# Expert weights in 2 MB chunks with four rows to a partition, and a reordered copy of x laid over the layer norm's vectors

## The chip, the cores and the metric

One core of a Trainium2 chip runs the whole program. The metric is device time in microseconds (us), the median of the runs; less is better.

## What is computed

A token block of 256 x 1024 in fp32 goes through a first block of two layers (a convolution mixer, then a gated linear recurrence), each followed by a layer norm, a mixture of experts and another layer norm; then through a second block of two layers with FFNs and attention, which the change doesn't touch. The expert part of the reference, cut to its core:

```
e_idx, gates = route(xf, w_router, b_router)      # top 2 of 4 experts in the best of 4 groups
def expert_block(args):
    xb, e = args
    hb = jax.nn.silu(xb @ w1[e]) * (xb @ w3[e])
    return hb @ w2[e]
...
x = layer_norm(ALPHA * x + m, ln1_g[layer], ln1_b[layer])
f = moe(x, w_router, b_router, moe_w1[layer], moe_w3[layer], moe_w2[layer])
x = layer_norm(ALPHA * x + f, ln2_g[layer], ln2_b[layer])
```

There are 16 experts in a layer. Each has three matrices of 1024 x 1024 fp32, so 12 MB an expert and 192 MB a layer. Every expert's weights are read once, whatever the routing.

## The kernel before

Each engine has its own program, and counting semaphores order them. In an expert stage these do the following.

SyncE (SP) loads the weights. A matrix comes in four chunks of 1 MB; the chunk of rows 256q to 256q+255 is laid out so that partition p holds the rows 256q+2p and 256q+2p+1, 8 KB that are contiguous in DRAM and in SBUF. A ring of 20 slots (`moe_ring`) holds the chunks in the order of use: six slots in the memory of the split buffers (`moe_split`), six of its own (`moe_own`), the six raw buffers of the projections (`raw`) and two over the transposed x (`moe_xt`). `MOE_FILL` is the order of the first 20 loads: raw, own, split, xt, each as soon as what lay there before is no longer needed (for the raw buffers `lo_ready`, the count of finished splits). After that, chunk m waits until chunk m - 20 is used (`moe_used`).

TensorE (PE) routes (transposes of x, logits, ranks), gathers the tokens of a pair of experts by matmuls with a selection matrix `picks` (`gather_pair`, L1895), and multiplies. `chunk` (L1911 inside `halves`) waits for the slot's landing, runs the chunk's two rows times two column halves, and counts `moe_used`. The profile has two records for each of these fp32 matmuls, so 8 records a chunk. Per expert: w1 into bank 0, w3 into bank 1, half of the next pair's gather, `turn_hidden` (L1926, the transpose of the hidden values), `turn_choice` (L1918, L1920), then w2 into bank 2. The scatter of the expert before (`add_expert`, L1904) stands after the first chunk of w1. As a chunk holds every second row of 256, the gather and `turn_hidden` read x and hid with a step of two elements (`every_second`).

ScalarE (ACT) copies the transposed x into `xT_hi` (L676), the logits into `logitsT` (L797) and applies Silu and the gate; VectorE (DVE) does the routing's arithmetic, the product of the hidden halves and its copy `heT`. GpSimd (POOL) does a quarter of each layer norm (L622, L624) and loads the vectors of the next one, `lng` and `lnb`, each broadcast to 128 partitions, on the software queue (`load_ln`, L582, L583), as soon as x is ready.

After the last expert come its scatter, the layer norm and the next projection or FFN, which wait for x. `raw_freed` says which expert chunk must be used before a raw buffer takes a projection's weights. `more_rounds` is for experts with more than 64 tokens, and doesn't run here.

## Time and profile before

| | us |
|---|---|
| median of 3 runs | 2420.2 |
| lowest and highest | 2419.14, 2425.11 |
| profiled execution, own time | 2426.17 |
| its span | 2424.5 |
| PE busy | 2205.9 |
| DVE busy | 935.3 |
| ACT busy | 716.7 |
| POOL busy | 71.4 |

The span is what the trace covers; the profiled execution's own time is 1.7 us longer, and 6.0 us over the median. Positions below are us from the start of the span. Expert stage 1 runs from about 179 to 620, stage 2 from about 787 to 1228. PE is the engine of the two kinds of instruction MATMUL and LDWEIGHTS (PEld). The ends of matmuls are modelled, so their starts are the better measure. SPq and POOLq stand for DMA issues of these engines; "[0.55 <-DMA x]" is an idle time and what ended it.

### The profile page before, as it was taken

The page shows a single profiled execution, that of the slowest core. Times are in us where ns is not written, and L with a number is a line of the kernel's source. Part 1 is how long each engine was busy: PE and PEld are TensorE (multiplying, and loading weights), DVE is VectorE, ACT ScalarE, POOL GpSimd, SP SyncE. Part 2 cuts the span into 40 slices and gives each one's busy share as a digit, 9 for nine tenths or more (in the row PEclk, how much of TensorE's full clock was granted, in tenths as well). Part 3 has the DMA queues.
Part 4 walks back from the last instruction along what each step waited for, and adds up shares of the span by engine and source line. Part 5 has one row for each costly group of instructions (what it writes and reads, how often), then busy time and mean ns, then how long its engine had stood idle before and what let it go on. Part 6 is the DMA issues. An engine that isn't in the chain of part 4 may idle for free.

```text
span 2424.5 us, 29444 instructions
## 1 busy us (share of the span) xinstructions
PE 2205.9 (91%) x12373; PEld 1535.5 (63%) x12373; DVE 935.3 (39%) x1251; ACT 716.7 (30%) x924; POOL 71.4 (3%) x78
## 2 busy tenths in 40 slices
PE   8869999998765999999869999789999999888999
PEld 6553433333554343333359988669998998767998
DVE  4740000000575000000055457645555456754554
ACT  3621000000362000000033344444344335444332
POOL 2000000000000000000010002000000000100000
PEclk9979999999887999999989999899999999988999
DMA  7189999999618999999975545135554555404551
GB/s 257 44 346 412 421 421 420 421 421 421 253 69 347 398 421 420 421 421 421 421 251 191 178 158 157 43 106 182 184 190 157 184 176 163 133 1 137 193 177 66
DMA packets 194684, 618.47 MB, mean 255 GB/s; under 512 B 10377, under 2 KB 119057, under 8 KB 145425
## 3 DMA queue, kind: packets, MB, share of 16 engines
q1 hardware_dynamic: 192432, 612.01, 66.4%
q0 software_dynamic: 2144, 4.94, 0.8%
q8 instruction: 78, 1.28, 0.2%
q14 instruction: 30, 0.24, 0.0%
HBM read 615.86 MB, written 1.05 MB: 254 GB/s over the span
## 4 chain that ended last, share of the span: by engine, by line
PE 72%; DMA 14%; DVE 8%; ACT 3%; DVEq 2%; issue 1%; SPq 0%; ACTq 0%
PE W L1911 18%; PE W L2073 7%; PE W L2075 7%; PE W L2074 7%; DMA raw<-in_moe_w 5%; DMA moe_split<-in_moe_w 5%; DMA moe_own<-in_moe_w 4%; PE acc L1797 4%; PE acc L1796 4%; PE acc L1800 4%; PE W L1743 4%; PE W L1744 4%; PE W L1745 4%; PE W L1895 2%; PE acc L1904 2%
## 5 line engine op out<-in xcount | busy, mean ns | idle before, releaser
L1053 DVE TENSOR_TENSOR w_lo<-raw,w_hi 128x2048 fp32r<-128x2048 f32 (+2 forms) x216 | 462.2, 2143 | 440.7 <-ACT w_hi L670 439.6
L670 ACT ACTIVATE w_hi<-raw 128x2048 fp32r<-128x2048 f32 (+2 forms) x216 | 382.3, 1772 | 547.9 <-PE W L2075 303.8
L2073 PE MATMUL W<-xT_hi,w_hi 128*128 128x256 f32 x1408 | 399.3, 284 | 1.6 <-DVE xT_lo L1085 1.6
L2075 PE MATMUL W<-xT_hi,w_lo 128*128 128x256 f32 x1408 | 398.1, 283 | 0.0
L2074 PE MATMUL W<-xT_lo,w_hi 128*128 128x256 f32 x1408 | 398.1, 283 | 0.0
L1319 DVE TENSOR_TENSOR hid<-W,hid 128x512 f32<-128x512 f32 x32 | 22.1, 692 | 742.4 <-PE W L1911 742.4
L2073 PEld LDWEIGHTS W<-xT_hi,w_hi 128*128 128x128 f32 x1408 | 269.7, 192 | 3.9 <-issue 2.0
L2074 PEld LDWEIGHTS W<-xT_lo,w_hi 128*128 128x128 f32 x1408 | 269.8, 192 | 1.7
L2075 PEld LDWEIGHTS W<-xT_hi,w_lo 128*128 128x128 f32 x1408 | 269.8, 192 | 0.0
L1911 PE MATMUL W<-moe_split,xe 128*64 128x512 f32 x672 | 153.9, 597 | 10.8 <-DMA moe_split<-in_moe_w 9.3
L1743 PE MATMUL W<-w_hi,xT_hi 128*128 128x474 f32 (+1 forms) x400 | 154.6, 387 | 6.8 <-DVE w_lo L1053 4.8
L1744 PE MATMUL W<-w_lo,xT_hi 128*128 128x474 f32 (+1 forms) x400 | 154.7, 387 | 0.0
L1745 PE MATMUL W<-w_hi,xT_lo 128*128 128x474 f32 (+1 forms) x400 | 154.2, 385 | 0.0
L1911 PE MATMUL W<-moe_own,xe 128*64 128x512 f32 x608 | 138.8, 597 | 9.2 <-DMA moe_own<-in_moe_w 9.0
L1796 PE MATMUL acc<-w_hi,hT_hi 128*128 128x512 f32 x352 | 138.8, 394 | 1.5 <-DVEq L1477 1.5
L1797 PE MATMUL acc<-w_lo,hT_hi 128*128 128x512 f32 x352 | 139.5, 396 | 0.0
L1911 PE MATMUL W<-raw,xe 128*64 128x512 f32 x576 | 132.1, 597 | 7.3 <-DMA raw<-in_moe_w 7.2
L1911 PEld LDWEIGHTS W<-moe_split,xe 128*64 128x64 f32 x672 | 45.4, 136 | 114.4 <-issue 88.4
L1800 PE MATMUL acc<-w_hi,hT_lo 128*128 128x512 f32 x352 | 110.6, 395 | 0.0
L1911 PEld LDWEIGHTS W<-moe_own,xe 128*64 128x64 f32 x608 | 41.3, 137 | 103.5 <-issue 76.1
L803 ACT ACTIVATE xe<-W 128x512 f32<-128x512 f32 x32 | 19.1, 597 | 283.3 <-PE W L1895 283.3
L1911 PEld LDWEIGHTS W<-raw,xe 128*64 128x64 f32 x576 | 39.0, 136 | 96.9 <-issue 77.5
(363 smaller groups left out, 2691.0 us busy)
## 6 DMA issues: line engine op xcount, KB each, us to landing
moe_own<-in_moe_w SPq DMA_DIRECT2D x120, 1024.0 KB, 26.4
moe_split<-in_moe_w SPq DMA_DIRECT2D x120, 1024.0 KB, 26.6
raw<-in_moe_w SPq DMA_DIRECT2D x108, 1024.0 KB, 26.4
raw<-in_ffn_w_gate SPq DMA_DIRECT2D x44, 1024.0 KB, 5.3
raw<-in_ffn_w_up SPq DMA_DIRECT2D x44, 1024.0 KB, 5.3
raw<-in_ffn_w_down SPq DMA_DIRECT2D x44, 1024.0 KB, 4.9
moe_xt<-in_moe_w SPq DMA_DIRECT2D x36, 1024.0 KB, 26.4
raw<-in_w_in SPq DMA_DIRECT2D x32, 948.0 KB, 4.9
```

What stands on the lines that cost most here:

```text
L670: s.activation(w_hi[split_slot(c)][:, 0:cols], raw[slot_of(c)][:, 0:cols], ACT.Copy).then_inc(hi_ready, 1)
L1053: v.tensor_tensor(w_lo[split_slot(c)][:, 0:cols], raw[slot_of(c)][:, 0:cols], w_hi[split_slot(c)][:, 0:cols].bitcast(F32), ALU.subtract).t ...
L1743: t.matmul(out, a_hi, b_hi, start=first, stop=False)
L1744: t.matmul(out, a_hi, b_lo, start=False, stop=False)
L1745: return t.matmul(out, a_lo, b_hi, start=False, stop=last)
L1796: t.matmul(acc[:, 2 * b + n, :], a_hi(k)[:, tok], hi[:, cols], start=st, stop=False)
L1797: t.matmul(acc[:, 2 * b + n, :], a_hi(k)[:, tok], lo[:, cols], start=False, stop=False)
L1800: last = t.matmul(acc[:, 2 * b + n, :], a_lo(k)[:, tok], hi[:, cols], start=False, stop=sp_)
L1911: last = t.matmul(W[CAP * n:CAP * (n + 1), bank, :], stationary[:, kc, :], weights[:, at0 + 512 * n:at0 + 512 * (n + 1)], start=(kc == 0), ...
L2073: t.matmul(out, hi, xT_hi[:, kc, :], start=(kc == 0), stop=False)
L2074: t.matmul(out, hi, xT_lo[:, kc, :], start=False, stop=False)
L2075: return t.matmul(out, lo, xT_hi[:, kc, :], start=False, stop=(kc == KC - 1))
```

## The change

A chunk becomes 2 MB: 512 rows of a matrix, four consecutive ones to a partition, so that a partition's run is 16 KB. A matrix is two chunks, an expert six, a layer 96. The ring has ten slots of 2 MB in the same memory: three over the split buffers, three of its own, three over pairs of raw buffers and one over the transposed x. In the first fill a slot over two raw buffers waits until both are free, and everything that counts chunks counts in the new unit.

Token columns are now taken with a step of four. For the gather, ACT writes `xp`, a copy of x in the order in which the gather reads it, once for each layer between the transposes and the logits; the gather then reads `xp` without a step, and PE waits for it once for each layer. `turn_hidden` reads hid with a step of four (`every_fourth`). `xp` takes 8 KB a partition, exactly the place of `lng` and `lnb`, so POOL loads the second layer norm's vectors of each layer only when the layer's last gather is done (`me["ga"]`).

```diff
+MOE_ROWS = 4
+MOE_Q = KC // MOE_ROWS
+MOE_CHUNKS = 3 * MOE_Q
-MOE_OWN = 6
+MOE_OWN = 3
...
+        xp = nc.alloc_sbuf_tensor_at("xp", [P, TB, D], F32, offset=region)
         lng = at("lng", [P, D])
         lnb = at("lnb", [P, D])
...
+        moe_ring = over("moe_split", SPLIT_SLOTS, split_base) + own + over("moe_raw", RAW_SLOTS // 2, raw_base) + over("moe_xt", 1, xt_base)
...
-            slot = MOE_RAW_AT + i
+            slot = MOE_RAW_AT + i // 2
...
-                    dst = moe_ring[slot][:].rearrange("p (k n) -> p k n", k=2)
-                    src = A[("moe_w1", "moe_w3", "moe_w2")[i]][layer, e, 256 * q:256 * (q + 1), :].rearrange("(p k) n -> p k n", k=2)
+                    dst = moe_ring[slot][:].rearrange("p (k n) -> p k n", k=MOE_ROWS)
+                    src = A[("moe_w1", "moe_w3", "moe_w2")[i]][layer, e, MOE_ROWS * P * q:MOE_ROWS * P * (q + 1), :].rearrange("(p k) n -> p k n", k=MOE_ROWS)
                     sp.dma_start(dst, src).then_inc(moe_landed[slot], 16)
...
-                        sp.wait_ge(lo_ready, c_end - (c_end - 1 - i) % RAW_SLOTS)
+                        sp.wait_ge(lo_ready, max(c_end - (c_end - 1 - i) % RAW_SLOTS for i in (2 * (m - MOE_RAW_AT), 2 * (m - MOE_RAW_AT) + 1)))
...
                     pool.wait_ge(x_ready, i + 2)
+                    if i % 2 == 0:
+                        pool.wait_ge(me["ga"], NE * (i // 2 + 1))
                     load_ln(i + 1)
...
                 transposed(N(1 + 2 * layer))
+                act.wait_ge(x_ready, 2 + 2 * layer)
+                for b in range(TB):
+                    last = s.activation(xp[:, b].rearrange("q (h k p) -> q h k p", h=MOE_Q, k=MOE_ROWS),
+                                        x[:, b].rearrange("q (h p k) -> q h k p", h=MOE_Q, k=MOE_ROWS), ACT.Copy)
+                last.then_inc(me["xp"], 1)
                 act.wait_ge(rt["logitsT"], i + 1)
...
-                        last = t.matmul(W[:, bank, j * P:(j + 1) * P].rearrange("p (a t) -> p a t", a=2), every_second(x[:, b], kc),
+                        last = t.matmul(W[:, bank, j * P:(j + 1) * P].rearrange("p (a t) -> p a t", a=2), xp[:, b, kc * P:(kc + 1) * P],
...
-                    last = t.transpose(W[:, 0, k * P:(k + 1) * P], every_second(hid, k), ident[:])
+                    last = t.transpose(W[:, 0, k * P:(k + 1) * P], every_fourth(hid, k), ident[:])
...
                 pe.wait_ge(me["pick"], NE * layer + 2)
+                pe.wait_ge(me["xp"], layer + 1)
...
-                    for k in range(2):
-                        last = halves(bank, stationary, 2 * q + k, moe_ring[m % MOE_SLOTS], k * D)
+                    for k in range(MOE_ROWS):
+                        last = halves(bank, stationary, MOE_ROWS * q + k, moe_ring[m % MOE_SLOTS], k * D)
                     return last.then_inc(moe_used, 1)
```

SyncE at the end of the first fill of layer 0, before: the last split slots, the two xt slots, and the first refills, which wait for `moe_used`. The number behind a name is that of the buffer.

```order
36 L471 DMA moe_split_147<-in_moe_w 128x2048 [waits used]
37 L471 DMA moe_split_148<-in_moe_w 128x2048 [waits used]
38 L471 DMA moe_xt_149<-in_moe_w 128x2048 [waits rt_logitsT]
39 L471 DMA moe_xt_150<-in_moe_w 128x2048 [waits rt_logitsT]
40 L471 DMA moe_split_143<-in_moe_w 128x2048 [waits moe_used]
41 L471 DMA moe_split_144<-in_moe_w 128x2048 [waits moe_used]
42 L471 DMA moe_split_145<-in_moe_w 128x2048 [waits moe_used]
43 L471 DMA moe_split_146<-in_moe_w 128x2048 [waits moe_used]
```

The same place now:

```order
27 L476 DMA moe_split_142<-in_moe_w 128x4096 [waits used]
28 L476 DMA moe_split_143<-in_moe_w 128x4096 [waits used]
29 L476 DMA moe_xt_147<-in_moe_w 128x4096 [waits rt_logitsT]
30 L476 DMA moe_split_141<-in_moe_w 128x4096 [waits moe_used]
31 L476 DMA moe_split_142<-in_moe_w 128x4096 [waits moe_used]
32 L476 DMA moe_split_143<-in_moe_w 128x4096 [waits moe_used]
33 L476 DMA moe_own_138<-in_moe_w 128x4096 [waits moe_used]
34 L476 DMA moe_own_139<-in_moe_w 128x4096 [waits moe_used]
```

There is one issue where there were two, and each refill waits for a chunk of twice the size.

ACT between the layer norm and the softmax of layer 0's routing, before:

```order
110 L718 ACTIVATE x<-x,nmr,rstd 128x1024 [waits ln_rs]
111 L676 ACTIVATE xT_hi<-W 128x512 [waits xt_ps] x4
112 L797 ACTIVATE logitsT<-W 16x256 [waits rt_logitsT]
113 L799 ACT_TABLE_LOAD
114 L799 ACTIVATE prob<-prob 128x32 [waits rt_max]
```

and now:

```order
110 L724 ACTIVATE x<-x,nmr,rstd 128x1024 [waits ln_rs]
111 L682 ACTIVATE xT_hi<-W 128x512 [waits xt_ps] x4
112 L804 ACTIVATE xp<-x 128x1024 [waits x_ready]
113 L804 ACTIVATE xp<-x 128x1024
114 L808 ACTIVATE logitsT<-W 16x256 [waits rt_logitsT]
115 L810 ACT_TABLE_LOAD
```

The two copies of x stand between the copies of the transposed x and that of the logits.

POOL from its part of the first layer norm on, before:

```order
38 L622 TENSOR_TENSOR x<-x,lng 128x512 [waits ln_in,ln_x1a]
39 L624 TENSOR_TENSOR x<-x,lnb 128x512
40 L582 DMA lng<-in_ln_g 128x1024 [waits x_ready]
41 L583 DMA lnb<-in_ln_b 128x1024
42 L622 TENSOR_TENSOR x<-x,lng 128x512 [waits ln_in,ln_x1a]
43 L624 TENSOR_TENSOR x<-x,lnb 128x512
44 L582 DMA lng<-in_ln_g 128x1024 [waits x_ready]
```

and now:

```order
38 L626 TENSOR_TENSOR x<-x,lng 128x512 [waits ln_in,ln_x1a]
39 L628 TENSOR_TENSOR x<-x,lnb 128x512
40 L586 DMA lng<-in_ln_g 128x1024 [waits me_ga,x_ready]
41 L587 DMA lnb<-in_ln_b 128x1024
42 L626 TENSOR_TENSOR x<-x,lng 128x512 [waits ln_in,ln_x1a]
43 L628 TENSOR_TENSOR x<-x,lnb 128x512
44 L586 DMA lng<-in_ln_g 128x1024 [waits x_ready]
```

The two loads stand where they stood, but the first of them waits for the gathers (`me_ga`) too; the next pair of loads is as before.

## Rows read from the trace of the kernel before

**Rows 1.** The page: slices of the span (DMA share, GB/s), and all packets.

```profile
DMA  7189999999618999999975545135554555404551
GB/s 257 44 346 412 421 421 420 421 421 421 253 69 347 398 421 420 421 421 421 421 251 191 178 158 157 43 106 182 184 190 157 184 176 163 133 1 137 193 177 66
DMA packets 194684, 618.47 MB, mean 255 GB/s; under 512 B 10377, under 2 KB 119057, under 8 KB 145425
```

**Rows 2.** Busy time of the engines by stretch, then clock, DMA share, GB/s.

```profile
179.00:443.00 264.00, 261.46 (x1308) 105.54 (x1308) 19.20 (x49) 29.16 (x57) 0.00 (x0) 1.00 1.00 414
443.00:620.00 177.00, 158.31 (x742) 56.00 (x740) 9.08 (x16) 14.31 (x29) 0.00 (x0) 1.00 1.01 419
```

**Rows 3.** Timeline of PE, late in stage 1 and early in stage 2: start, us, what.

```profile
451.22 1.94 PE L1911 MATMUL W<-moe_split,xe 128*64 128x512 f32 x8 [0.55 <-DMA moe_split<-in_moe_w]
453.70 1.94 PE L1911 MATMUL W<-moe_own,xe 128*64 128x512 f32 x8 [0.54 <-DMA moe_own<-in_moe_w]
...
517.78 2.15 PE L1895 MATMUL W<-picks,x 128*128 128x128 f32 x16
...
547.60 2.15 PE L1895 MATMUL W<-picks,x 128*128 128x128 f32 x16
...
853.56 2.15 PE L1895 MATMUL W<-picks,x 128*128 128x128 f32 x16
...
879.78 2.15 PE L1895 MATMUL W<-picks,x 128*128 128x128 f32 x16
```

**Rows 4.** Timeline of SyncE: the first refills of layer 0.

```profile
181.27 8.91 SPq L471 DMA_DIRECT2D moe_split<-in_moe_w  x6
```

**Rows 5.** DMA in 170 to 190 us: GB/s in 40 slices of 0.5 us.

```profile
GB/s 344 475 426 410 475 344 442 442 393 475 360 442 459 360 475 311 115 66 33 16 0 0 0 0 131 147 279 442 360 475 426 328 410 344 410 377 377 410 377 459
```

**Rows 6.** Timeline of PE: first two experts of layer 0, and its end.

```profile
179.29 10.52 PE L1911 MATMUL W<-moe_split,xe 128*64 128x512 f32 x48 [0.69 <-ACT xe L803]
...
196.58 7.09 PE L1911 MATMUL W<-moe_own,heT 128*64 128x512 f32 x32 [0.23 <-DVE heT L1321]
203.50 1.89 PE L1911 MATMUL W<-raw,xe 128*64 128x512 f32 x8
...
615.38 1.94 PE L1911 MATMUL W<-moe_own,heT 128*64 128x512 f32 x8 [0.35 <-DMA moe_own<-in_moe_w]
...
618.26 1.99 PE L1904 MATMUL acc<-hid,pickT 64*128 64x512 f32 x8 [0.94 <-ACT hid L821]
```

**Rows 7.** DMA in 300 to 400 us, steady loading of 8 KB packets.

```profile
GB/s 419 419 419 423 423 416 419 419 419 423 423 419 419 429 419 423 419 416 423 419 423 419 423 419 419 419 426 416 423 423 419 419 423 423 426 419 423 416 419 419
DMA packets 5773, 42.08 MB, mean 421 GB/s; under 512 B 641, under 2 KB 641, under 8 KB 641
```

**Rows 8.** DMA in 617 to 627 us, a burst of 2 KB packets (odd_w_in).

```profile
DMA packets 1914, 3.82 MB, mean 382 GB/s; under 512 B 54, under 2 KB 54, under 8 KB 1913
```

**Rows 9.** DMA in 154 to 170 us: the software queue (packets, MB, share).

```profile
q0 software_dynamic: 288, 1.05, 16.4%
```

**Rows 10.** Timeline of POOL: the load of the vectors for layer norm 2.

```profile
154.11 0.60 POOL L582 DMA_DIRECT2D lng<-in_ln_g  x1 [2.08 <-DVEq L1137]
```

**Rows 11.** Timeline of ACT: layer norm and routing of layer 0.

```profile
146.53 1.24 ACT L718 ACTIVATE x<-x,nmr,rstd 128x1024 f32<-128x1024 f32 x1 [0.50 <-DVEq L1118]
154.59 2.07 ACT L676 ACTIVATE xT_hi<-W 128x512 fp32r<-128x512 f32 x4 [6.81 <-PE W L1702]
161.30 0.37 ACT L797 ACTIVATE logitsT<-W 16x256 f32<-16x256 f32 x1 [4.65 <-PE W L1745]
```

**Rows 12.** Weight loads of turn_hidden and turn_choice: ns min/median/max.

```profile
L1926 PEld LDWEIGHTS W<-ident,hid x128: 194/206/219, 195.0 to 1216.1; 128*128 128x128 f32 x128
...
L1918 PEld LDWEIGHTS W<-ident,picks x64: 140/147/152, 195.5 to 1216.3; 128*128 128x128 f32 x64
```

**Rows 13.** The page's DMA queues: instruction fetch (packets, MB, share).

```profile
q8 instruction: 78, 1.28, 0.2%
```

More of the change, by code:

```diff
@@ L260, in build_program, with over @@
         count_max = at("count_max", [P, 1])
[L261 to L265 removed]
+        own = [at(f"moe_own{i}", [P, MOE_ROWS * D]) for i in range(MOE_OWN)]
+        def over(name, n, offset):
+            return [nc.alloc_sbuf_tensor_at(f"{name}{i}", [P, MOE_ROWS * D], F32, offset=offset + i * MOE_ROWS * D * 4) for i in range(n)]
+        moe_ring = over("moe_split", SPLIT_SLOTS, split_base) + own + over("moe_raw", RAW_SLOTS // 2, raw_base) + over("moe_xt", 1, xt_base)
         ov_raw = own[0][:, 0:D]
@@ L1973, in experts @@
                     tokens = xe[e // 2 % 2][:, :, CAP * (e % 2):CAP * (e % 2 + 1)]
-                    for q in range(4):
+                    for q in range(MOE_Q):
                         chunk(m + q, 0, tokens, q)
@@ L1977, in experts @@
                             add_expert(e - 1)
-                    for q in range(4):
-                        chunk(m + 4 + q, 1, tokens, q)
+                    for q in range(MOE_Q):
+                        chunk(m + MOE_Q + q, 1, tokens, q)
                     if e + 2 < NE:
@@ L1988, in experts @@
                     pe.wait_ge(me["hT"], one)
-                    for q in range(4):
-                        chunk(m + 8 + q, 2, heT, q)
+                    for q in range(MOE_Q):
+                        chunk(m + 2 * MOE_Q + q, 2, heT, q)
                 add_expert(NE - 1)
```

32 lines of the change are left out of this document (13 added, 19 removed).

## The prediction

> **What bounds the kernel now.** I read the slices of the page first, then the stretches of the two expert stages, then TensorE's timeline inside them and SyncE's list of DMA issues. In the page's slices the DMA engines are full and move 398 to 421 GB/s in two blocks, slices 4 to 10 and 14 to 20 [rows 1]: the two expert stages, whose weights (2 layers x 192 chunks of 1.049 MB, 402.7 MB) are two thirds of the page's 618.47 MB [rows 1]. PE reads busy there as well, so the slices alone don't settle who waits. The stretches do: in both halves of a stage DMA stays full, while PE's busy share falls from 99% (261.46 of 264.00 us) to 89% (158.31 of 177.00 us) [rows 2].
>
> With full slots one expert takes PE 879.78 - 853.56 = 26.22 us; late in the stage it takes 547.60 - 517.78 = 29.82 us [rows 3]. Twelve chunks of 1 MB at 421 GB/s, 2.491 us each, are 29.9 us, so the late pace is that of the transfers. The crossover is at 451.22 us, where PE first waits 0.55 us for a chunk, and then again for the next, 2.48 us later [rows 3]. The ring's 20 MB hide the deficit of 3.7 us an expert for ten experts. Since PE is the faster, each freed slot is taken at once and the transfers never stop: **the end of a stage is the first refill, plus 172 MB of transfers behind it, plus what PE does after the last landing.** In layer 0 the refill is issued at 181.27 us [rows 4] and the last chunk started at 615.38 us on a wait for DMA [rows 6]: 434 us, against 172 x 2.491 = 428.4 us. Layer 1 repeats this. Before the first refill the ring is full and the DMA engines idle for about 4 us [rows 5]; whatever is loaded before that point is free.
>
> **Packet cost.** The steady stretch of 100 us has 5773 packets for 42.08 MB, 641 of them short: each 1 MB DMA gives every engine 8 packets of 8 KB and one short one, at 421 GB/s [rows 7]. In a burst of 2 KB packets (32 and one short per engine and MB) the rate is 382 GB/s, 2.745 us per MB [rows 8]. So 24 packets cost 0.254 us, 10.6 ns each. The change makes 16 KB runs, thus 4 packets and half a short one per MB: 4.5 fewer. By that slope this saves 48 ns per MB, 8.2 us over 172 MB. The lower bound is zero or less, since no row shows an expert packet of 16 KB; the 2 KB burst may owe part of its slowness to the DRAM side, and what is then lost per byte doesn't shrink. I take 4.5 us, a little above the middle, because the short packets do halve. Per layer: **-4.5 us (0 to -8.2).**
>
> **First refill.** The first slot is free after 8 more matmul records. 32 records take 7.09 us and 8 take 1.89 us [rows 6], so 8 more are 1.73 us; nothing loads meanwhile, the ring being full. **+1.7 us.** The initial fill still ends before PE needs it: it is all but over by 178.5 us [rows 5], ahead of the first expert matmuls at 179.29 us [rows 6], and though three of the raw chunks now wait for their partner's split, the vectors' 1 MB leaves that fill.
>
> **Last chunk.** After the last landing PE multiplies 2 MB instead of 1: **+1.7 us.** Before, the scatter starts 618.26 - 615.38 = 2.88 us after the landing [rows 6]; now about 4.6.
>
> **The two vectors.** lng and lnb were issued by POOL at 154.11 us, in the free fill [rows 10]. xp now lies over them, so POOL waits for the stage's last gather, at 547.60 us [rows 3], where DMA has been the bound for 100 us. Their 288 packets hold 16.4% of 16 us, 2.6 us of all engines [rows 9], which the expert stream loses: **+2.5 us.** Behind the waiting POOL stands only its part of the next layer norm, over 60 us later, so nobody waits for POOL. The loads after the second layer norm (i = 1) don't move.
>
> **Copies of x.** ACT gets two 128x1024 copies between xT_hi, over by 156.7 us, and logitsT at 161.30 us, idle for 4.65 us [rows 11]. An activation of that size takes 1.24 us [rows 11], together 2.5 us: hidden. At twice that for the strided read, 5.0 us, 0.3 us of each layer would show. PE's new wait for xp is long over when the picks are ready. The gather reads xp without a stride, at best a few tenths less in the prologue. Both 0.
>
> **turn_hidden** reads hid with a step of four. Its weight loads at a step of two take 206 ns against 147 ns for picks without one [rows 12]. Were each of four 200 ns dearer, that is 0.8 us an expert, and an expert in the DMA-bound half has 29.82 - 26.22 = 3.6 us to spare; in the first half it only moves the crossover. What shows is part of one expert's tail, 0.1 us or so. Here a rule speaks against the change. The Trainium skill, "SBUF — State Buffer", section "Door 1: The DMA port swizzle", says that lines are 16 bytes and that each access to a new line pays; a step of four fp32 hits a new one every time. No row of before has that step. By it the price is real but falls into PE's spare time, and the sum stays.
>
> **The sum.** Per layer -4.5 + 1.7 + 1.7 + 2.5 + 0.1 = +1.5 us; two layers +3 us. Against the profiled execution's own time of 2426.2 us (span 2424.5) that is 2429; against the median of 2420.2 us, 6 us lower than the profiled run, it is 2423. The FFN and mixer stages are not touched, since the chunks of one layer still end in the same slots and the raw buffers come free at the same point of the stage.
>
> **Rivals.** A measurement of this kernel tells 0.3%, 7.3 us, from no change: 2412.9 to 2427.5.
> (a) Forecast: packets save about half the slope, 2423 us. Chance 0.50.
> (b) The full slope: 5.9 fixed cost - 8.2, times two, is -4.6 us: 2416 (costs here and below: 1.7 + 1.7 + 2.5). For it: both rates are steady. Chance 0.15.
> (c) The packets' cost vanishes altogether: 9 packets x 10.6 ns = 95 ns per MB, 16.4 us a layer, net -21 us: 2399. Against it: half the packets remain. The likelier form takes some 70 ns, 12 us a layer, 2408. It becomes "faster" from 55 ns per MB. Chance 0.10. The Trainium skill, "DMA: Bandwidth & Descriptors", section "Where 436 GB/s comes from", puts the ceiling at 435.2 GB/s; by it 1 MB takes 2.409 us, an estimate of 82 ns saved, and the sum would be -16 us, 2404. In the steady 100 us no slice of 2.5 us is above 429 [rows 7].
> (d) The other side: 16 KB packets run worse than two of 8 KB, for instance because the sixteen engines now read 64 KB apart. At 1% less rate a layer loses 4.3 us more, 5.9 + 4.3 times two is +20 us: 2441. It decides from the point where the saving is under 2.3 us a layer. For it: the only 16 KB packets of before, the 78 of instruction fetch, hold 0.2% of 16 engines, about 1.0 us each [rows 13], three times an 8 KB packet; against it, they are lone packets queued among others. Chance 0.12.
> (e) The change doesn't do what it says: runs of 16 KB are sent as two packets of 8 KB. Only half a short packet per MB goes, 0.5 x 10.6 ns x 172 = 0.9 us. Then 5.9 - 0.9 = 5.0, times two, +10 us: 2430. Chance 0.08.
> (f) PE becomes the bound: the strided load and the clock. Waits of 1.4 us in place of 0.55 us could drop the clock, which stays at 1.00 in the DMA-bound half now [rows 2]. PE would need over 3.6 us an expert more; at 5 us, six experts a layer lose 1.4 us each, +17 us: 2440. Chance 0.05.
>
> **The numbers.** Likeliest 2423. The range must leave out at most 2 in 10: from 2407 (inside the likelier form of c) to 2438 (d up to 0.7% less rate), which takes in a, b, e and about half of c and d. Faster by over 0.3%: c, a part of b's spread and the upper end of a, together 0.17. Slower: d, e, f and the lower end of a, 0.26. Within 0.3%: 0.57.
>
> **What would show it.** In the profile after: 48 packets of 16 KB per expert and engine in place of 96 of 8 KB, so half the packets in a steady 100 us (5773 to some 2900), with the rate in it: 425 GB/s for (a), 429 for (b), 432 and up for (c), under 421 for (d); packets unchanged near 5450 for (e). SyncE's first refill 3.7 us after PE's first chunk instead of 2.0. The scatter 4.6 us after the last landing. POOL's issues of lng near 548 us with the software queue's 288 packets there. turn_hidden's weight loads over 206 ns. The clock at 1.00 throughout. The prediction is wrong if the last landing is not where the stream's rate puts it, that is if PE or a gap in the stream sets it.

## Result, and the profile after

| | before | after |
|---|---|---|
| median, us | 2419.96 (12 runs, 2417.12 to 2426.66) | 2416.6 (12 runs, 2415.37 to 2418.4) |
| profiled execution's own time (span), us | 2426.2 (2424.5) | 2416.76 (2415.0) |
| ratio after / before | | 0.9983, 95% interval 0.9975 to 0.9991 |

The change makes the kernel 0.17% faster, 3 to 4 us. Forecast were 2423 us, 3 us slower, with a range of 2407 to 2438: the time lies in the range, on the other side of zero, and within the 0.3% called no change.

The page of the changed kernel, beside [rows 1]: the same bytes in fewer packets, and the slices of the expert stages at 426 to 429 GB/s where 420 to 421 stood.

```profile
GB/s 258 27 348 411 427 427 426 429 427 427 245 53 348 381 428 428 427 428 428 426 257 178 190 147 165 51 102 175 180 191 157 183 180 168 133 13 140 192 178 66
DMA packets 167035, 618.45 MB, mean 256 GB/s; under 512 B 7305, under 2 KB 115985, under 8 KB 142353
```

The DMA view of 300 to 400 us, beside [rows 7]:

```profile
DMA packets 2936, 42.71 MB, mean 427 GB/s; under 512 B 328, under 2 KB 328, under 8 KB 328
```

2936 packets for 42.71 MB, half of the 5773 before, so a run of 16 KB is one packet. At 427 GB/s 1 MB takes 2.456 us, before 2.491.

The timelines of SyncE's queue, of PE and of POOL in layer 0's expert stage (start, us, engine, line, tile, count, idle time before and its releaser), beside [rows 3, 4, 6]:

```profile
178.50 10.52 PE L1922 MATMUL W<-moe_split,xe 128*64 128x512 f32 x48 [0.69 <-ACT xe L814]
...
182.20 7.19 SPq L476 DMA_DIRECT2D moe_split<-in_moe_w  x3
...
546.44 0.60 POOL L586 DMA_DIRECT2D lng<-in_ln_g  x1 [394.88 <-PE W L1906]
...
596.61 3.65 PE L1922 MATMUL W<-moe_split,xe 128*64 128x512 f32 x16 [0.55 <-DMA moe_split<-in_moe_w]
601.50 3.65 PE L1922 MATMUL W<-moe_own,xe 128*64 128x512 f32 x16 [1.24 <-DMA moe_own<-in_moe_w]
...
611.35 3.65 PE L1922 MATMUL W<-moe_own,heT 128*64 128x512 f32 x16 [0.22 <-DMA moe_own<-in_moe_w]
615.94 1.99 PE L1915 MATMUL acc<-hid,pickT 64*128 64x512 f32 x8 [0.94 <-ACT hid L832]
```

The first refill comes 3.70 us after PE's first chunk (before 1.98), POOL issues lng at 546.44 us, the last chunk starts at 611.35 us, on DMA, and the scatter 4.59 us behind it (before 2.88). A ledger of both stages, in us, each time a difference of two starts in the timeline (layer 1 is read in the same way as layer 0, whose lines are shown):

| layer 0 / layer 1 | before | after |
|---|---|---|
| PE's first chunk to first refill | 1.98 / 1.97 | 3.70 / 3.69 |
| first refill to last chunk's start | 434.11 / 433.84 | 429.15 / 429.56 |
| last chunk's start to the scatter | 2.88 / 2.87 | 4.59 / 4.59 |
| PE's first chunk to the scatter | 438.97 / 438.68 | 437.44 / 437.84 |

A stage is 1.5 and 0.8 us shorter, 2.4 us together. The profiled spans differ by 9.5 us: 0.8 us ahead of the first chunk (179.29 to 178.50 us), 2.4 us in the two stages, and 7.7 us behind the last one, less 1.3 us between the stages, where the changed kernel took longer (170.31 us from scatter to first chunk, before 168.98 us). The difference behind the last stage shows in the view of stretches at one place, in before and in after (stretch, us, busy time and count of PE, PEld, DVE, ACT, POOL, then granted clock, DMA share, GB/s):

```profile
2140.00:2240.00 100.00, 87.22 (x498) 75.00 (x498) 51.69 (x119) 42.23 (x102) 0.00 (x0) 0.83 0.23 74
```

```profile
2140.00:2240.00 100.00, 88.08 (x562) 76.35 (x560) 56.63 (x122) 44.56 (x97) 0.00 (x0) 0.91 0.30 96
```

This code isn't touched by the change. The granted clock is 0.83 in one and 0.91 in the other, and PE, busy for 87% and 88%, gets through 498 matmuls instead of 562. From layer 1's scatter to the end of the span it is 1198.6 us before (2424.5 - 1225.92) and 1190.9 us after. The section at the end comes back to this; that before's profiled execution is 6 us over its median fits it. So only the 2.4 us in the stages are traced to the change; what the medians differ by beyond that isn't.

ACT's timeline in front of the stage, beside [rows 11]:

```profile
154.12 2.06 ACT L682 ACTIVATE xT_hi<-W 128x512 fp32r<-128x512 f32 x4 [6.82 <-PE W L1713]
156.04 4.01 ACT L804 ACTIVATE xp<-x 128x1024 f32<-128x1024 f32 x2
160.64 0.37 ACT L808 ACTIVATE logitsT<-W 16x256 f32<-16x256 f32 x1 [0.59 <-PE W L1756]
```

The copies of x take 2.0 us each, not 1.24 us; they fit with 0.59 us left of the 4.65 us that were idle. Two groups of PE's weight loads in the DMA-bound half of after (count, busy us, mean ns):

```profile
L1906 PEld LDWEIGHTS W<-picks,xp 128*128 128x128 f32 x64 | 7.4, 191 | 3.2 <-issue 3.2
...
L1937 PEld LDWEIGHTS W<-ident,hid 128*128 128x128 f32 x24 | 3.4, 208 | 3.4 <-DVE hid L1330 3.4
```

turn_hidden's loads (L1937) take 208 ns at a step of four, and 206 ns at a step of two [rows 12]: nothing. The gather's (L1906), now without a step, take 191 ns.

### The profile page after: what moved, and what is told of

Its sections match the earlier page's. It is cut to its first block, busy times and chain, and to the rows that moved or that the text cites. A ratio compares the mean times of both kernels' runs of the same rounds, so it can differ in the third digit from the quotient of the medians.

```text
span 2415.0 us, 29260 instructions
## 1 busy us (share of the span) xinstructions
PE 2189.3 (91%) x12373; PEld 1530.1 (63%) x12373; DVE 935.1 (39%) x1251; ACT 724.6 (30%) x928; POOL 69.8 (3%) x78
## 4 chain that ended last, share of the span: by engine, by line
PE 71%; DMA 15%; DVE 8%; ACT 3%; DVEq 2%; issue 1%; ACTq 0%
PE W L1922 17%; DMA moe_own<-in_moe_w 15%; PE W L2085 7%; PE W L2087 7%; PE W L2086 7%; PE acc L1808 4%; PE acc L1807 4%; PE acc L1811 4%; PE W L1754 4%; PE W L1755 4%; PE W L1756 4%; PE W L1906 2%; PE acc L1915 1%; DVE w_lo L1064 1%; PE W L1744 1%
## 5 line engine op out<-in xcount | busy, mean ns | idle before, releaser
L1922 PE MATMUL W<-moe_raw,xe 128*64 128x512 f32 x576 | 129.2, 595 | 9.7 <-DMA moe_raw<-in_moe_w 9.7
L1922 PEld LDWEIGHTS W<-moe_raw,xe 128*64 128x64 f32 x576 | 40.8, 137 | 95.3 <-issue 82.2
```

What stands on the lines that cost most here:

```text
L1922: last = t.matmul(W[CAP * n:CAP * (n + 1), bank, :], stationary[:, kc, :], weights[:, at0 + 512 * n:at0 + 512 * (n + 1)], start=(kc == 0), ...
```

## Experiments

Twelve kernels in three groups. Each ratio is against the kernel before on the same chip at the same time (its medians there: 2419.9, 2420.7 and 2419.5 us); the changed kernel's is 0.9983. Where a few us are argued on, the ledger above, taken from each run's trace, tells more than the medians: the whole kernel's times spread over up to 15 us, while a stage's differ by some tenths of a microsecond to 2.3 us between the two layers of one run. A difference under 1 us in one stage is therefore weak evidence.

### What each part of the change costs

**Without the copy of x.** The gather reads x with a step of four, and the vectors are loaded early again. In the changed kernel:

```
-        xp = nc.alloc_sbuf_tensor_at("xp", [P, TB, D], F32, offset=region)
...
-                    if i % 2 == 0:
-                        pool.wait_ge(me["ga"], NE * (i // 2 + 1))
...
-                act.wait_ge(x_ready, 2 + 2 * layer)
-                for b in range(TB):
-                    last = s.activation(xp[:, b].rearrange(...
-                last.then_inc(me["xp"], 1)
...
-                        last = t.matmul(W[:, bank, ...], xp[:, b, kc * P:(kc + 1) * P],
+                        last = t.matmul(W[:, bank, ...], every_fourth(x[:, b], kc),
```

> The changed kernel without the copy xp: the gather reads x with a step of four, ACT copies nothing, and POOL loads the vectors of layer norm 2 as early as before the change. Theory: the stream of expert weights sets the end of a stage, so the two vectors' 1 MB late in the stage costs 2.6 us a layer, and the strided weight loads of PE lie in its spare time (turn_hidden's went from 206 to 209 ns when its step went from two to four). Expected: the changed kernel's 2416.6 less 5, 2411.5 us, ratio to before 0.9965; the last expert chunk of layer 0 lands 2.6 us sooner after the first refill (426.5 us in place of 429.2). Rival, the line rule: a step of four on x makes each of the gather's weight loads much dearer, the prologue's 32 records grow from 6.15 to 9 us or more and the start of the stage moves by 3 us a layer; then the ratio stays at 0.9983 or above.

Measured: 2431.0 us, ratio 1.0047 (1.0033 to 1.0061), 20 us off. Groups of PE's weight loads in 224 to 443 us, and PE's timeline:

```profile
L1898 PEld LDWEIGHTS W<-picks,x 128*128 128x128 f32 x128 | 30.5, 328 | 6.5 <-issue 6.5
```

```profile
224.74 4.00 PE L1898 MATMUL W<-picks,x 128*128 128x128 f32 x16
...
252.81 4.00 PE L1898 MATMUL W<-picks,x 128*128 128x128 f32 x16
...
617.25 7.09 PE L1914 MATMUL W<-moe_own,heT 128*64 128x512 f32 x32 [0.22 <-DVE heT L1324]
```

With the step of four a weight load of the gather takes 328 ns instead of 191 ns, 16 matmuls of it 4.00 us instead of 2.05 us. An expert takes PE 252.81 - 224.74 = 28.07 us instead of 26.13 us. The stream needs 12 x 2.456 = 29.5 us for one, so it is still the slower of the two, but by only 1.4 us an expert, and in sixteen experts this doesn't eat the 20 MB (49 us) that the ring holds at the start: PE never waits for a transfer, and PE sets the end. From its first chunk to the scatter it is 444.19 and 442.50 us, 6.8 and 4.7 us more than in the changed kernel. 1.7 us of the first come from the clock, which was granted at 0.55 in 181 to 184.5 us: the first 48 matmuls take 12.22 us instead of 10.52. The gather ahead of each stage takes 7.73 us instead of 6.15 and 5.99. The copy of x isn't there for a few tenths of a microsecond in the prologue, as the prediction had it; it keeps PE from setting the end of the stage.

**The same with both ends in halves.** The first refill and the last chunk of each stage as two DMAs of 1 MB.

```
+                    if m == MOE_SLOTS:
+                        sp.wait_ge(half_used, layer + 1)
+                    sp.dma_start(dst[:, 0:2], src[:, 0:2]).then_inc(moe_half, 16)
+                    if m == MOE_SLOTS:
+                        sp.wait_ge(moe_used, MOE_LAYER * layer + 1)
+                    sp.dma_start(dst[:, 2:4], src[:, 2:4]).then_inc(moe_landed[slot], 16)
```

> As the kernel without xp, and in each layer two of the 96 chunks come as two DMAs of 1 MB (rows 0, 1 and rows 2, 3 of each partition): the first refill, whose first half is issued when PE is half through chunk 0, and the last chunk, whose first half PE can use while the second still loads. Theory: the coarser chunk costs 1.7 us at the first refill and 1.7 us after the last landing, so this gives 3.4 us a layer back, less 0.1 us for the shorter packets: 2405 us, ratio 0.9937, refill issued 2.0 us after PE's first chunk and the scatter 2.9 us after the last landing. Rival: the fill and the end are covered elsewhere (the layer norm waits for something else, the refill's lateness is made up by a fuller queue): the time stays at 2411.5, ratio 0.9965.

Measured: 2429.8 us, ratio 1.0047 (1.0033 to 1.0061), the same as without halves. It says nothing on the ends, since PE sets the end of this kernel, and confirms that reading: from PE's first chunk to the scatter it is 442.50 and 442.48 us, layer 1's value of the run above, whenever the transfers come.

**Only the late vectors, in the kernel before.**

```
                     pool.wait_ge(x_ready, i + 2)
+                    if i % 2 == 0:
+                        pool.wait_ge(me["ga"], NE * (i // 2 + 1))
                     load_ln(i + 1)
```

> The kernel before, with nothing changed but POOL's wait for the last gather ahead of the loads for layer norm 2. Theory: 1.05 MB are moved from a fill that ends early into a stream that is the bound, 2.6 us a layer: 2420 + 5 = 2425 us, ratio 1.0021, the last chunk of layer 0 lands 436.7 us after the first refill in place of 434.1. Rival: the software queue's packets fit between those of the other queue, or the fill's end is late too, and nothing changes: 2420, ratio 1.000, 434.1 us.

Measured: 2425.0 us, ratio 1.0018 (1.0006 to 1.0029). Its timelines:

```profile
181.65 7.19 SPq L471 DMA_DIRECT2D moe_split<-in_moe_w  x5
...
618.10 1.94 PE L1913 MATMUL W<-moe_own,heT 128*64 128x512 f32 x8 [0.41 <-DMA moe_own<-in_moe_w]
```

From the first refill to the last chunk 436.45 us, 2.3 us more than 434.11; in layer 1 436.87 us, 3.0 us more than 433.84. The vectors do cost the stream their own bytes.

**2 MB DMAs with two runs of 8 KB in a partition.** The size of the change without its packets. The copy of x and `turn_hidden` follow the new order of rows, with a step of two.

```
-  dst = moe_ring[slot][:].rearrange("p (k n) -> p k n", k=MOE_ROWS)
-  src = ...rearrange("(p k) n -> p k n", k=MOE_ROWS)
+  dst = moe_ring[slot][:].rearrange("p (h k n) -> p h k n", h=2, k=2)
+  src = ...rearrange("(h p k) n -> p h k n", h=2, k=2)
```

> The changed kernel with 2 MB chunks whose partitions hold two runs of 8 KB in place of one of 16 KB (two blocks of 256 rows; xp, the hidden values' transpose and the rest follow). Theory: the rate comes from the run's length, 10 ns per packet, and the short packets count for little: the steady rate falls back from 427 to about 422 GB/s, each layer is 6.5 us longer than in the changed kernel, 2430 us, ratio 1.004. Rival: it comes from the number of DMAs (half the issues and short packets): the rate stays near 427 and the time at 2417, ratio 0.998.

Measured: 2431.5 us, ratio 1.0054 (1.0039 to 1.0069). DMA in 300 to 400 us:

```profile
DMA packets 5453, 42.08 MB, mean 421 GB/s; under 512 B 320, under 2 KB 320, under 8 KB 320
```

421 GB/s, the rate of before, with half the DMAs and half the short packets. From first refill (183.85 us) to last chunk (619.47 us) it is 435.6 us; without the vectors' 2.3 us that is 433.3 us, 0.8 us under before. In layer 1 it is 435.95 us, without 2.2 us 433.7 us, 0.1 us under before. What the change wins comes from the length of the run, as the theory of this run had it; fewer DMAs and short packets are worth 0.8 us a stage at most.

**4 KB runs in the kernel before**, to see how a packet's cost goes with its length. As a chunk's rows now go to the partitions one after the other, the gather and `turn_hidden` read without a step here.

```
-  src = ...[layer, e, 256 * q:256 * (q + 1), :].rearrange("(p k) n -> p k n", k=2)
+  src = ...[layer, e, 256 * q:256 * (q + 1), :].rearrange("(k p) n -> p k n", k=2)
```

> The kernel before (1 MB DMAs) with each partition's two rows taken 128 rows apart, so that its runs are 4 KB instead of 8 KB long. Theory (each packet costs about the same, whatever its length: 10.6 ns between 2 KB and 8 KB packets, about 9 ns between 8 KB and 16 KB ones): 8 more packets per engine and MB, 72 to 85 ns per MB: 407 to 409 GB/s and some 10700 packets in the steady 100 us, 12.4 to 14.6 us a stage over 172 MB, 2445 to 2449 us, ratio to the kernel before 1.010 to 1.012. Rival (a cost that only very short runs have, and 16 KB runs gained by something else): 4 KB is like 8 KB, 421 GB/s, 2420 us.

Measured: 2441.1 us, ratio 1.0106 (1.0081 to 1.0131).

```profile
DMA packets 10587, 40.88 MB, mean 409 GB/s; under 512 B 621, under 2 KB 621, under 8 KB 10581
```

```profile
613.26 1.94 PE L1910 MATMUL W<-moe_own,xe 128*64 128x512 f32 x8 [0.61 <-DMA moe_own<-in_moe_w]
615.82 1.94 PE L1910 MATMUL W<-moe_own,xe 128*64 128x512 f32 x8 [0.62 <-DMA moe_own<-in_moe_w]
```

PE, waiting for each chunk, shows the spacing of landings more finely than the rate does: 2.56 us per MB here. In the kernel before it is 2.485 us (below), in the changed one (601.50 - 596.61) / 2 = 2.445 us. With the 2.745 us of the 2 KB burst [rows 8], which is a rate over 10 us of another tensor and thus the roughest of the four, this makes a series:

```profile
600.43 1.94 PE L1911 MATMUL W<-moe_split,xe 128*64 128x512 f32 x8 [0.55 <-DMA moe_split<-in_moe_w]
602.91 1.94 PE L1911 MATMUL W<-moe_own,xe 128*64 128x512 f32 x8 [0.55 <-DMA moe_own<-in_moe_w]
605.40 1.94 PE L1911 MATMUL W<-moe_own,xe 128*64 128x512 f32 x8 [0.55 <-DMA moe_own<-in_moe_w]
```


| run | packets per engine and MB | us per MB | ns per packet saved by the next step |
|---|---|---|---|
| 2 KB | 33 | 2.745 | 11.6 (0.185 us / 16) |
| 4 KB | 17 | 2.56 | 9.4 (0.075 us / 8) |
| 8 KB | 9 | 2.485 | 8.9 (0.040 us / 4.5) |
| 16 KB | 4.5 | 2.445 | |

The whole stage says the same: from first refill to last chunk it is 445.63 and 446.14 us with 4 KB runs, 11.5 and 12.3 us more than before, which is 8.4 and 8.9 ns for each of the eight packets. From 4 KB up a packet costs about 9 ns beside its bytes, whatever its length; the slope of 10.6 ns that I drew from the 2 KB burst is a little steep, and half of it, which I took, is too little.

**16 KB runs in 1 MB DMAs.** Each chunk as two DMAs, one for partitions 0 to 63 and one for 64 to 127.

```
-  sp.dma_start(dst, src).then_inc(moe_landed[slot], 16)
+  sp.dma_start(dst[0:64], src[0:64]).then_inc(moe_landed[slot], 16)
+  sp.dma_start(dst[64:128], src[64:128]).then_inc(moe_landed[slot], 16)
```

> The changed kernel, every chunk sent as two DMAs of 1 MB that cover 64 partitions each, both into the same slot and waited for together. The runs stay 16 KB long and the number of DMAs is that of the kernel before. Theory (the length of the run decides, the DMA's size doesn't): over the same 100 us 427 GB/s, some 3260 packets, about 650 of them short; at most 1 us a stage for the short ones, 2416.6 to 2418.6 us, ratio 0.999. Rival (what was saved beyond the linear slope belongs to the short packets and the fewer DMAs): the rate is 424 to 425 GB/s, 2.8 us a stage more, 2422 us, ratio 1.001; a DMA on 64 partitions that reaches only a part of the 16 engines would show as a much lower rate.

Measured: 3317.7 us, ratio 1.353.

```profile
DMA packets 1643, 21.46 MB, mean 215 GB/s; under 512 B 333, under 2 KB 333, under 8 KB 333
...
q1 hardware_dynamic: 1640, 21.42, 100.7%
```

Half the rate, 215 GB/s, while the 16 engines are 100.7% busy: each packet takes about twice as long. So the trace doesn't show idle engines. It fits engines that share something that a half of the partitions reaches only half of; the trace itself doesn't name it. The Trainium skill, "SBUF — State Buffer", section "Door 1: The DMA port swizzle", names it: partitions 0 to 63 lie on eight of sixteen ports. By it a DMA on 64 such partitions can't have the full rate, and the trace agrees, with 215 GB/s. My theory of this run only named the engines as a risk; it had the wrong part of the path. Whether 16 KB runs do as well in 1 MB units was thus not told apart, though the 2 MB DMAs with 8 KB runs say that the unit hardly matters at that length.

**The copies of x made twice.**

```
-                for b in range(TB):
-                    last = s.activation(xp[:, b]...
+                for r in range(2):
+                    for b in range(TB):
+                        last = s.activation(xp[:, b]...
+                    if r == 0:
+                        s.drain()
```

> The changed kernel with ACT's two copies of x made twice. Theory (the copies, 2.0 us each, are hidden but with only 0.59 us left in front of logitsT): 4.0 us more work, 3.4 us of it in front of the first expert chunk of each stage, 2416.6 + 6.8 = 2423.4 us, ratio to the kernel before 1.0014. Rival (more of the chain from logitsT to the gather has slack, or the initial fill sets the start): 2416.6 us, 0.9985.

Measured: 2424.8 us, ratio 1.0018 (1.0007 to 1.003).

```profile
155.23 2.06 ACT L682 ACTIVATE xT_hi<-W 128x512 fp32r<-128x512 f32 x4 [6.82 <-PE W L1716]
...
165.10 0.36 ACT L811 ACTIVATE logitsT<-W 16x256 f32<-16x256 f32 x1
```

From xT_hi to logitsT 9.87 us instead of 6.52 us, 3.35 us more for the 4.0 us added, as the theory had it. PE's first expert chunk comes at 183.72 us, 28.49 us after xT_hi instead of 24.38 us, so the 3.35 us arrive in full, and 0.8 us more, of which the gather has 0.4 us (6.53 us instead of 6.15) at a granted clock of 0.56 instead of 0.62. The chain from logitsT to the first expert chunk has no slack; the copies are free by 0.6 us.

### What the ends and the vectors are worth

**Both ends in halves, with the copy of x.** The edit of halves above, in the changed kernel.

> The changed kernel, with its first refill and its last chunk in each expert stage sent as two DMAs of 1 MB, each half waited for and freed by itself; the copy of x stays, so that TensorE keeps its pace. Theory (the two ends cost 1.7 us each, because of the 2 MB unit): the first refill is issued 1.85 us after PE's first chunk begins instead of 3.70 us, and the scatter follows the last landing by 2.8 us instead of 4.6 us. That is 3.6 us a stage: 2416.6 - 7.2 = 2409.4 us, ratio to the kernel before 0.9957. Rival (the stream gives back what the earlier start wins, since the second half of the refill waits for its slot, or PE sets the end): 2416 us, ratio 0.998.

Measured: 2416.5 us, ratio 0.999 (0.9975 to 1.0005). Timelines of SyncE's queue and of PE:

```profile
180.42 0.33 SPq L484 DMA_DIRECT2D moe_split<-in_moe_w  x1
...
185.57 3.76 SPq L480 DMA_DIRECT2D moe_split<-in_moe_w  x2
```

```profile
178.44 10.52 PE L1934 MATMUL W<-moe_split,xe 128*64 128x512 f32 x48 [0.69 <-ACT xe L826]
...
597.62 3.65 PE L1934 MATMUL W<-moe_split,xe 128*64 128x512 f32 x16 [0.52 <-DMA moe_split<-in_moe_w]
...
608.49 7.09 PE L1934 MATMUL W<-moe_own,heT 128*64 128x512 f32 x32 [0.23 <-DVE heT L1344]
616.52 1.99 PE L1927 MATMUL acc<-hid,pickT 64*128 64x512 f32 x8 [0.94 <-ACT hid L844]
```

From PE's first chunk to the scatter it is 438.08 us in layer 0 and 435.74 us in layer 1, 0.6 us more and 2.1 us less than in the changed kernel, where the theory had 3.6 us less: it falls in its size. The first refill is issued at 180.42 us, 1.98 us after PE's first chunk, as forecast. At the end, the last two chunks now follow without a wait for DMA, 7.09 us from 608.49 us on: they wait for heT, made by a chain that begins with the third chunk from the end, 2 MB as well. From the fourth chunk from the end, the last one for which PE waits on DMA in every one of these runs, to the scatter it is 18.90 us in both layers, against 19.33 and 19.41 us: 0.4 and 0.5 us less, not 1.7. The rest of the difference, 1.1 us more and 1.6 us less, lies in the stream ahead of it. In layer 0 the stream lost 0.8 us at a place that no edit touches (from 496.49 to 507.00 us, 10.51 us where the changed kernel has 9.70). The runs below and the table behind them tell more of the start.

**The vectors behind the stream.**

```
-                        pool.wait_ge(me["ga"], NE * (i // 2 + 1))
+                        pool.wait_ge(moe_used, MOE_LAYER * (i // 2 + 1) - 1)
```

> The changed kernel, with POOL waiting for the stage's last chunk but one to be multiplied (a moment at which the last landing is over) instead of the last gather, before it loads lng and lnb. Theory (the 1 MB of the vectors takes 2.6 us out of the expert stream): from the first refill to the start of the last chunk 426.6 us instead of 429.15 us in layer 0, and the vectors land by 618 us, ahead of their use at 625 us; the weights of the next stage, whose slots were all filled at 629 us with a gap up to 632 us, move up to 2.6 us into that gap. 2416.6 - 5.2 = 2411.4 us, ratio to the kernel before 0.9965. Rival (the next stage's first weights come 2.6 us later and it starts later by as much): 2416.6 us, 0.9985, the gain given back.

Measured: 2415.6 us (2408.1 to 2422.9), ratio 0.9976 (0.996 to 0.9991); the interval holds the expected 0.9965 and the rival's 0.9985. The trace decides:

```profile
183.66 7.20 SPq L476 DMA_DIRECT2D moe_split<-in_moe_w  x3
```

```profile
610.49 3.65 PE L1922 MATMUL W<-moe_own,heT 128*64 128x512 f32 x16 [0.22 <-DMA moe_own<-in_moe_w]
615.08 1.99 PE L1915 MATMUL acc<-hid,pickT 64*128 64x512 f32 x8 [0.94 <-ACT hid L832]
```

426.83 us from the first refill to the last chunk (427.35 us in layer 1), 2.3 and 2.2 us less than after; from the scatter to PE's first work on the next stage, at 627.68 us, it is 12.60 us, as in the changed kernel (615.94 to 628.54 us). The gain isn't given back at the start of the next stage. In full it would be 2.3 + 2.2 = 4.5 us; the medians show less of it.

**Both together.**

> Both of these edits in the changed kernel. If the terms add (7.2 us for the ends, 5.2 us for the vectors): 2404.2 us, ratio to the kernel before 0.9935. If one of them hides the other: 2409 to 2411 us, 0.996.

Measured: 2413.8 us, ratio 0.9968 (0.9956 to 0.9979), where 0.9935 was expected if the terms add and 0.996, which lies in the interval, if one hides the other. Its stages:

```profile
180.73 10.52 PE L1934 MATMUL W<-moe_split,xe 128*64 128x512 f32 x48 [0.69 <-ACT xe L826]
...
595.59 3.65 PE L1934 MATMUL W<-moe_split,xe 128*64 128x512 f32 x16 [0.54 <-DMA moe_split<-in_moe_w]
...
614.49 1.99 PE L1927 MATMUL acc<-hid,pickT 64*128 64x512 f32 x8 [0.94 <-ACT hid L844]
```

433.76 us from PE's first chunk to the scatter (433.40 us in layer 1), 3.7 and 4.4 us less than in the changed kernel. The vectors make 2.3 and 2.2 us of it, as in the run above; the ends add 1.4 and 2.2 us, about half of the 3.6 us forecast. So neither term hides the other: the term of the ends was too large.

**The tail in halves, at both places.** The third chunk from the end and the last one.

```
+MOE_HALVED = (*range(MOE_SLOTS, MOE_SLOTS + HALF_REFILLS), *(MOE_LAYER - i for i in (3, 1)))
```

with HALF_REFILLS = 0, and a semaphore for each halved chunk.

> The changed kernel with the last chunk of the last expert's second matrix and the last chunk of all (the third from the end and the last one of a stage) each sent as two 1 MB DMAs, and nothing else. Theory (the halved last chunk alone gained nothing since the third chunk from the end, 2 MB too, set off a chain of PE, DVE and ACT work as long as the transfers behind it; both must be halved): the last chunk's landing to the scatter 2.8 us instead of 4.6 us, 1.8 us a stage, 2416.6 - 3.6 = 2413.0 us, ratio to the kernel before 0.9971. Rival (PE's chain over the whole last expert sets the end): the scatter comes 14.0 us after PE starts on the third chunk from the end, as with the last chunk alone halved, and the time is 2416 us, 0.9983.

Measured: 2423.8 us, ratio 1.001 (0.9999 to 1.0022), neither theory's value. The eleven times go from 2414.1 to 2426.6 us, five of them up to 2418.5 us at a mean clock of 0.958 to 0.959 and six from 2423.8 us on at 0.954 to 0.956; the profile is one of the five. In it the tail behaves as forecast in layer 1 and not in layer 0. PE's timeline, and the stretches of the two tails (the column behind POOL is the granted clock):

```profile
607.54 8.78 PE L1936 MATMUL W<-moe_own,heT 128*64 128x512 f32 x32 [0.77 <-DMA moe_own<-in_moe_w]
617.26 1.99 PE L1929 MATMUL acc<-hid,pickT 64*128 64x512 f32 x8 [0.93 <-ACT hid L846]
...
1215.65 7.09 PE L1936 MATMUL W<-moe_own,heT 128*64 128x512 f32 x32 [0.77 <-DMA moe_own<-in_moe_w]
1223.66 1.99 PE L1929 MATMUL acc<-hid,pickT 64*128 64x512 f32 x8 [0.93 <-ACT hid L846]
```

```profile
607.50:611.00 3.50, 3.46 (x10) 1.24 (x12) 0.00 (x0) 0.00 (x0) 0.00 (x0) 0.52 1.00 402
1215.50:1219.00 3.50, 3.35 (x16) 1.44 (x18) 0.00 (x0) 0.00 (x0) 0.00 (x0) 1.00 1.04 398
```

From PE's start on the last but one chunk to the scatter 9.72 us and 8.01 us. The 32 matmuls stretch over 8.78 us in layer 0 instead of 7.09 us, and the cause is the clock, not a late landing: in 607.5 to 611 us it was granted at 0.52, close to the level of 1.2 GHz, and the first weight loads follow each other at 0.86 us instead of 0.43 us. Just before, PE had been busy for 1.98 of 3.5 us (604 to 607.5 us) at a granted clock of 1.00; in layer 1 it had been just as busy (1.98 of 3.5 us, 1212.1 to 1215.6 us), and there the clock stayed at 1.00. What made it fall isn't shown. PE's first chunk to the scatter: 437.90 and 436.39 us, so +0.5 and -1.5 us against the changed kernel; without the 1.7 us of the clock the first would be -1.2 us.

**Three refills and the tail in halves, the vectors behind.** HALF_REFILLS = 3.

> That kernel, with the first three refills of each stage in halves as well, each half issued as its half slot comes free, and the vectors loaded behind the stream. Theory (the first refill in halves gained nothing since the second slot came free at the same time as before and the stream had to wait for it; PE frees 1 MB every 1.7 us and the stream takes 2.5 us for one, so three refills in halves never run dry): the stream starts 1.7 us earlier after PE's first chunk and stays full, so from PE's first chunk to the last chunk's landing 1.7 us less; with the tail's 1.8 us and the vectors' 2.3 us 5.8 us a stage, 2416.6 - 11.6 = 2405.0 us, ratio to the kernel before 0.9938. Rival (the start gives nothing again): 2408.4 us, 0.9952.

Measured: 2411.3 us (5 runs, 2406.4 to 2412.6), ratio 0.9964 (0.9951 to 0.9978). It has the lowest ratio of the study and is faster than the kernel before; that it beats the changed kernel rests on ratios taken in different groups, 0.9964 against 0.9983, whose intervals overlap a little, and on its stages:

```profile
179.76 10.52 PE L1936 MATMUL W<-moe_split,xe 128*64 128x512 f32 x48 [0.69 <-ACT xe L828]
...
595.13 3.65 PE L1936 MATMUL W<-moe_split,xe 128*64 128x512 f32 x16 [0.57 <-DMA moe_split<-in_moe_w]
...
613.12 1.99 PE L1929 MATMUL acc<-hid,pickT 64*128 64x512 f32 x8 [0.93 <-ACT hid L846]
```

433.36 us from PE's first chunk to the scatter (432.98 us in layer 1), 4.1 and 4.9 us less than after, where 5.8 us were expected, and 0.4 us less than with one refill and the last chunk in halves. The DMA view of the 270 us behind PE's first chunk, of after and of this kernel, prices the start:

```profile
DMA packets 7764, 113.21 MB, mean 419 GB/s; under 512 B 853, under 2 KB 853, under 8 KB 853
```

```profile
DMA packets 8221, 113.57 MB, mean 421 GB/s; under 512 B 904, under 2 KB 904, under 8 KB 904
```

0.36 MB more, 0.9 us and not 1.7 us. The stages of all runs with the copy of x, layer 0 / layer 1, with the bytes of that view:

| | first chunk to the fourth from the end, us | from there to the scatter, us | MB in 270 us |
|---|---|---|---|
| after | 418.11 / 418.43 | 19.33 / 19.41 | 113.21 / 113.23 |
| vectors behind | 415.77 / 416.25 | 19.34 / 19.39 | 113.18 / 113.22 |
| first refill and last chunk in halves | 419.18 / 416.84 | 18.90 / 18.90 | 113.34 / 113.82 |
| these and the vectors behind | 414.86 / 414.51 | 18.90 / 18.89 | 113.60 / 113.81 |
| both chunks of the tail in halves | 418.23 / 418.42 | 19.67 / 17.97 | 113.18 / 113.25 |
| these, three refills, the vectors behind | 415.37 / 415.00 | 17.99 / 17.98 | 113.57 / 113.69 |

The second column repeats within 0.1 us: the last chunk in halves gives 0.4 to 0.5 us, both chunks of the tail 1.3 to 1.4 us (the 19.67 holds the 1.7 us of the clock). The first column is rougher. Against the run with the same vectors, one refill in halves gives 0.9 and 1.7 us in one run and -1.1 and 1.6 us in the other, three refills 0.4 and 1.3 us. By the bytes one refill brings 0.1 to 0.6 MB more and three 0.4 to 0.5 MB. So the theory of the last run, that one refill in halves gains nothing and three are needed, isn't borne out: three bring no more than one, and either about 1 us of the 1.7 us.

## Why the prediction missed the sign

The mechanism for the end of a stage held: it is first refill, stream, tail, and PE waits for DMA up to the last chunk. The step that failed is a size in the sum, "I take 4.5 us, a little above the middle, because the short packets do halve": the packets saved 6.9 us a stage. With that term alone put right the sum's +1.5 us becomes -0.9 us.

- **Packets, -4.5 us (0 to -8.2).** With the vectors out of the stream, refill to last chunk is 426.83 and 427.35 us against 434.11 and 433.84 us: **-6.9 us** on average (7.3 and 6.5), 40 ns per MB. By the spacing of landings alone it is 0.040 x 172 = 6.9 us as well, give or take 1 us for the reading. The slope of [rows 7, 8] would have given 8.2. I halved it for a doubt (the 2 KB burst may be slow for another reason), which 4 KB runs have now priced: the slope above 4 KB is about 9 ns, not 10.6 ns, so the doubt was worth 1.3 us and not 3.7. The reason given for going over the middle, the short packets, is worth 0.8 us at most, as the 2 MB DMAs with 8 KB runs show.
- **First refill, +1.7.** The refill is later by 1.72 us, exactly. What it costs was tested only from the other side, by refills in halves: about 1 us comes back, with a spread from -1.1 to 1.7 us, so that the full 1.7 us isn't shown.
- **Last chunk, +1.7.** 4.59 - 2.88 = 1.71 us, and 1.3 to 1.4 us come back when both 2 MB chunks of the tail are split, 0.4 to 0.5 us when only the last is. That the chunk before counts too, the working did not see.
- **Vectors, +2.5.** 2.3 and 2.2 us when taken out (429.15 - 426.83 in layer 0), 2.3 and 3.0 us when put in (436.45 - 434.11 in layer 0).
- **Copies of x, hidden.** Hidden, but in part by luck: 2.0 us each instead of 1.24 us, and 0.6 us from showing. "At twice that, 0.3 us would show" was close.
- **The gather reads xp without a stride, "at best a few tenths less".** The right comparison was the gather from x at a step of four: 1.95 us an expert, and with it a kernel that is bound by PE. The rival with PE as the bound (f) looked for this in turn_hidden, where a step of four costs 2 ns more than one of two. The rule that I set beside it, of the Trainium skill, "SBUF — State Buffer", section "Door 1: The DMA port swizzle", with its lines of 16 bytes, each new one of which costs, fits the gather's loads (192 ns without a step, 196 at two, 328 at four) and not turn_hidden's (141, 206, 208 ns), where the measurement decides.
- **turn_hidden, +0.1.** 208 ns for 206 ns: 0, where up to 200 ns had been allowed for.
- **Rivals.** The nearest was (b), 2416 us, the full slope; the rate of 427 GB/s lies between the marks of (a), 425, and (b), 429. (c) falls (427, not 432 and up), (d) falls (the rate rose), (e) falls (2936 packets), and (f) falls (the granted clock is 1.00 in 443 to 620 us, though PE waits 1.24 us for chunks).

The sum with measured terms: -6.9 + 1.7 + 1.7 + 2.3 = -1.2 us a stage, -2.4 us in all. The ledger has -1.5 and -0.8 us, the same on average, as these terms are taken from it; the medians have -3.4 us. With fixed costs of 5.9 us against a saving between 0 and 8.2 us the sign hung on that one term, and a value from the middle of a range isn't evidence for a sign.

## What to carry to other kernels

Where a stream of transfers sets the end, a longer run per partition was worth about 9 ns per packet saved, here 1.6% of the time per MB from 8 KB to 16 KB, and a larger unit is charged at both ends and in whatever has to make room; write both columns down before choosing the unit, and keep what isn't part of the stream out of it until the last byte has landed. Splitting the last unit alone gives little when the unit before it feeds the chain to the last one; here both had to be split for 1.3 of the 1.7 us. At the start the first refill in halves gave about 1 us, and two more refills in halves nothing on top. Before striding a weight load, look whether the matrix unit has time to spare: here the copy that avoids the stride costs nothing and saves the kernel from another bound.

## What the hardware showed that I had not expected

- **One step of four, two prices.** The gather's weight loads, 128x128 of fp32 read at a step of four, take 328 ns against 191 ns, turn_hidden's of the same shape and step 208 ns against 206 ns at a step of two [rows 12]. In the run with 4 KB runs, where neither has a step, they take 192 and 141 ns: so the gather's load pays at four, turn_hidden's already at two. The first is of x, for a product with picks, the second of hid, for a transpose; which difference makes the price wasn't tried.
- **ACT's strided copy.** 128x1024 of fp32 with a step of four on the input takes 2.0 us; an activation of that size without one takes 1.24 us [rows 11].
- **Half of the partitions, half of the rate**, with every engine fully busy (215 against 427 GB/s).
- **The clock moves more than the change does.** In stretches with the same code behind the expert stages the granted clock differs from execution to execution, and so do the times: the profile of both edits together has 0.82 in 1540 to 1640 us, that with three refills in halves 0.93:

```profile
1540.00:1640.00 100.00, 87.45 (x491) 74.21 (x491) 50.84 (x122) 42.27 (x102) 3.75 (x7) 0.82 0.23 66
```

```profile
1540.00:1640.00 100.00, 86.40 (x558) 74.20 (x557) 54.14 (x121) 46.51 (x106) 3.74 (x7) 0.93 0.30 89
```

From layer 1's scatter to the end of the span the first takes 2415.4 - 1215.38 = 1200.0 us and the second 2404.7 - 1213.77 = 1190.9 us. 7.2 us of these 9.1 lie in that one stretch: from the same place in the code to the same place (L2195 to L2104 in the first, L2197 to L2106 in the second) it takes 1635.84 - 1541.99 = 93.85 us and 1627.33 - 1540.63 = 86.70 us. So a single stretch at a lower clock goes with twice what the change brings. A gain of 3 us in an earlier stage is better read from that stage's own times than from a median of a dozen runs.
